# A decoder layer on one core: weight tiles in two halves, scores issued one head ahead, the residual read in four pieces

## The edit

1. **Halves.** A tile is loaded in two transfers of 512 KB (row blocks 0 to 7 and 8 to 15), each with a semaphore of its own. ACT rounds it and DVE subtracts it in two instructions each. PE waits for `wlo`'s first half ahead of row block 0 and for the second ahead of row block 8. SP loads a half as soon as the same half of tile n - 2 is split.
2. **Scores ahead.** In the head loop PE makes the scores of head h + 1 right after it has turned head h's probabilities, ahead of head h's values; DVE's score work of h + 1 stands ahead of its split. Before the first head PE runs 4 row blocks of the first merge gate, and ACT copies the last query tile out ahead of its split. The merge gates' two banks swap places. The head loops are unrolled.
3. **Branch and output tiles.** At the end of the branch tiles DVE makes the last `mL` ahead of its split, and ACT splits after its last `mH`.
4. **Paced residual.** POOL reads x1 in four pieces, each after three more `w_out` tiles, and then `hrow`.
5. **Squares.** ACT writes the squares of x1 to 16 blocks of their own (`xsq`, where `mH` lay) and no longer waits for PE. DVE adds them in a tree of four instructions (8, 4, 2, 1 blocks), and PE makes one sum over features instead of 16, within the third up tile. In this first pair of up tiles no split stands in the convolution. The second up tile follows the first at a distance of 4 blocks.
6. **Ends of the parts.** The split after a part's last up tile stands behind the last `aL` on both engines.
7. **`newc`.** In the last part PE turns the saved rows in five groups behind the down tiles 1 to 5.

```diff
@@ SP
-                if not first:
-                    sp.wait_ge(lo_ready, n - 1)
-                sp.dma_start(raw[:, slot, 0:kn, :], src).then_inc(loaded[slot], 16)
+                for w in range(2):
+                    if w * 8 >= kn:
+                        break
+                    if not first:
+                        sp.wait_ge(lo_ready, (n - 2) * 2 + (w + 1))
+                    rows = slice(8 * w, min(8 * w + 8, kn))
+                    sp.dma_start(raw[:, slot, rows, :], src[:, rows, :]).then_inc(loaded[slot][w], 16)
@@ POOL
-            po.dma_start(x1[:], xt_dram.rearrange("p (k t) -> p k t", k=KT)).then_inc(x1_in, 16)
+            for q in range(4):
+                po.wait_ge(used, N_OUT + 2 + 3 * q)
+                po.dma_start(x1[:, 4 * q:4 * q + 4, :], ...).then_inc(x1_in, 16)
@@ ACT
+            def split(n, half, slot):
+                act.wait_ge(loaded[slot][0], half * 16 + 16)
                 if not isinstance(n, int) or n >= 2:
                     act.wait_ge(used, n - 1)
+                act.activation(whi[:, slot, 0:8], raw[:, slot, 0:8], ACT.Copy).then_inc(hi_ready, 1)
+                act.wait_ge(loaded[slot][1], half * 16 + 16)
+                act.activation(whi[:, slot, 8:16], raw[:, slot, 8:16], ACT.Copy).then_inc(hi_ready, 1)
...
-                split_after(n)
+                if m < N_A - 1:
+                    split_after(n)
                 act.wait_ge(used, n + 1)
                 act.activation(kvq[:, m, :], ps[:, m % 2, 0:T], ACT.Copy).then_inc(free[m % 2], 1)
...
-                if k >= 2:
-                    act.wait_ge(x_add, k - 1)
-                act.activation(sq[:, k % 2, :], x1[:, k, :], ACT.Square).then_inc(x_sq, 1)
+                act.activation(xsq[:, k, :], x1[:, k, :], ACT.Square).then_inc(x_sq, 1)
@@ DVE
+                for w in range(2):
+                    rows = slice(8 * w, 8 * w + 8)
+                    dve.wait_ge(hi_ready, n * 2 + (w + 1))
+                    TT(wlo[:, slot, rows], raw[:, slot, rows], whi[:, slot, rows].bitcast(F32), ALU.subtract
+                       ).then_inc(lo_ready, 1)
...
+            head_scored(0)
+            for h in range(HEADS):
+                for qt in range(2):
+                    weighted(...)
+                if h < HEADS - 1:
+                    head_scored(h + 1)
+                gate_step(h % 2, h // 2)
+                head_low(h)
...
+            def square_sum(half):
+                dve.wait_ge(x_sq, KT)
+                if half < 8:
+                    dve.wait_ge(x_add, {4: 1, 2: 2, 1: 3}[half])
+                TT(xsq[:, 0:half, :], xsq[:, 0:half, :], xsq[:, half:2 * half, :], ALU.add).then_inc(x_add, 1)
...
+                                square_sum(8)
+                                split_after(n0)
+                                square_sum(4)
+                                square_sum(2)
+                                square_sum(1)
+                                split_after(n0 + 1)
                                 root_rows()
-                                split_after(n0)
...
+                        if final(j, par, 1):
+                            split_after(n0 + 2 * cnt - 1)
@@ PE
+                    if w in (0, 8):
+                        pe.wait_ge(lo_ready, n * 2 + (w // 8 + 1))
...
+            for h in range(HEADS):
+                par, m = h % 2, h // 2
+                if h == 0:
+                    merge_gate(par, m, 1)
+                    scores(h)
+                    merge_gate(par, m, 2)
+                else:
+                    head_values(h - 1)
+                    if h == 1:
+                        pe.wait_ge(free[1], N_A // 2)
+                    merge_gate(par, m, 1)
+                    merge_gate(par, m, 2)
+                turned_probs(h, 0)
+                merge_gate(par, m, 3)
+                turned_probs(h, 1)
+                if h < HEADS - 1:
+                    scores(h + 1)
+            head_values(HEADS - 1)
...
                     pe.wait_ge(hist_ok, 4)
-                    gemm(n0 + 2, n0 % 2, ps[:, up_bank(1, 0), 0:T], hH, hL, all16)
+                    gemm(n0 + 2, n0 % 2, ps[:, up_bank(1, 0), 0:T], hH, hL, all16[:12], done=False, stop=False)
+                    pe.wait_ge(x_add, 4)
+                    product(ps[:, 7, 0:T], c_("mean_d"), xsq[:, 0, :]).then_inc(mean_ps, 1)
+                    gemm(n0 + 2, n0 % 2, ps[:, up_bank(1, 0), 0:T], hH, hL, all16[12:], start=False)
                     pe.wait_ge(mean_v, 2)
...
+                        if part == 2 and isinstance(j, int) and 0 < 2 * j + u <= 5:
+                            rows_out(2 * j + u - 1)
```

More of the change, by code:

```diff
@@ L769, in _ @@
             scaled_q(0)
+            split_after(N_MG - 1)
             for g in range(GROUPS):
@@ L931, in merged @@
                     m, c = j * 2 + v, N_AB + v + 2
-                    if last:
+                    if not last:
+                        split(j * 2 + c, j + c // 2, c % 2)
+                    elif v == 0:
                         split_after(N_AB + m)
-                    else:
-                        split(j * 2 + c, j + c // 2, c % 2, j + 1)
                     act.wait_ge(mg_mix, m + 1)
@@ L1035, in turn @@
                             square(j * 2 + u, u, j)
-                    turns(act, KT // 2 - 1, turn)
+                            if isinstance(j, int) and 0 < 2 * j + u <= 5:
+                                rows_out(2 * j + u - 1)
+                    for j in range(3):
+                        turn(j)
+                    with act.Fori(3, KT // 2 - 1) as j:
+                        turn(j)
                     for u in range(2):
@@ L1392, in turn @@
                     TT(mix[:, v, :], mix[:, v, :], mix2[:, v, :], ALU.add).then_inc(mg_mix, 1)
-                    split(m + (N_AB + 2), (N_AB + v) % 2)
+                    last = isinstance(j, int) and m == KT - 1
+                    if not last:
+                        split(m + (N_AB + 2), (N_AB + v) % 2)
                     dve.wait_ge(mg_hi, m + 1)
@@ L1674, in _ @@
             pe.wait_ge(gsel_ok, 1)
-            for par in range(2):
-                pe.wait_ge(free[par], N_A // 2)
+            pe.wait_ge(free[0], N_A // 2)
+            FIRST, SECOND = 4, 12
             def merge_gate(par, m, part=0, n=N_MG, bank=None):
@@ L1681, in merge_gate @@
                     pe.wait_ge(gs_rd[par], m)
-                tiles = (all16, all16[:12], all16[12:])[part]
-                gemm(m * 2 + (n + par), (N_MG + par) % 2, ps[:, 1 + 4 * par if bank is None else bank, 0:T], hH, hL,
-                     tiles, wait=(part < 2), done=(part != 1), start=(part < 2), stop=(part != 1))
+                k0, k1 = ((0, KT), (0, FIRST), (FIRST, SECOND), (SECOND, KT))[part]
+                gemm(m * 2 + (n + par), (N_MG + par) % 2, ps[:, 5 - 4 * par if bank is None else bank, 0:T], hH, hL,
+                     all16[k0:k1], done=(k1 == KT), start=(k0 == 0), stop=(k1 == KT))
@@ new lines, in scores @@
+            def scores(h):
+                g, par = h // HPG, h % 2
+                pe.wait_ge(q_ok, h + 1)
+                if h:
+                    pe.wait_ge(sc_rd, h * 2)
+                for qt in range(2):
+                    product(ps[:, 4, qt * NCMP:(qt + 1) * NCMP], qst[:, par, qt * P:qt * P + P], ckT[:])
+                for qt in range(2):
+                    nk = (qt + 1) * P
+                    q = qst[:, par, qt * P:qt * P + P]
+                    product(ps[:, 2 + qt, 0:nk], q, kvq[:, 4 + g, 0:nk])
+                    product(ps[:, 2 + qt, nk:2 * nk], q, kvq[:, 8 + g, 0:nk]).then_inc(sc_ps, 1)
@@ new lines, in head_values @@
+            def head_values(h):
+                g = h // HPG
+                if h:
+                    pe.wait_ge(ol_ok, h)
+                for qt in range(2):
+                    pe.wait_ge(pt_ok, h * 2 + (qt + 1))
+                    out = ps[:, 0, qt * P:qt * P + P]
+                    for br, col in enumerate((6 + g, 10 + g)):
+                        for kt in range(qt + 1):
+                            product(out, kvtok[:, kt, col * P:col * P + P], pT[qt][:, br * (qt + 1) + kt, :],
+                                    start=(br == 0 and kt == 0), stop=False)
+                    ins = product(out, cv[0:NCMP, :], pTc[0:NCMP, qt, :], start=False)
+                ins.then_inc(ov_ps, 1)
@@ L2033, in turn @@
                             pe.wait_ge(a_lo, i0)
-                            gemm(n0, n0 % 2, ps[:, 0, 0:T], aH, aL, tiles[-1:], wait=False, start=False)
+                            gemm(n0, n0 % 2, ps[:, 0, 0:T], aH, aL, tiles[-1:], start=False)
                         else:
                             gemm(j * 2 + (n0 + u), (n0 + u) % 2, ps[:, u, 0:T], aH, aL, tiles)
-                turns(pe, KT // 2, turn)
+                        if part == 2 and isinstance(j, int) and 0 < 2 * j + u <= 5:
+                            rows_out(2 * j + u - 1)
+                if part < 2:
+                    turns(pe, KT // 2, turn)
```

(5 more changed lines are left out.)

183 lines of the change are left out of this document (74 added, 109 removed).

## What the kernel has to compute

```python
h = rmsnorm(x, ln1)
(q_a, kvc, kvs, kvw, g_nsa, q_b, f_b, i_b, og_b, g_mrg) = split(h @ w_in)
o_a  = nsa_mixer(...)        # 8 heads: compressed, selected and window branch, softmax each
o_hg = hgrn2_chunked(...)    # 8 heads of a gated linear recurrence
mixed = (sigmoid(ga) * (o_a @ w_a) + sigmoid(gb) * (o_hg @ w_b)) @ w_o
x1 = x + rmsnorm(mixed, ln2)
u  = rmsnorm(x1, ln3) @ w_up         # 2048 -> 2 * 5632
c  = causal depthwise conv of width 3 over u
y  = x1 + rmsnorm((gelu(c_gate) * c_a) @ w_dn, ln4)
```

## The kernel as it stood

| | us |
|---|---|
| median of 3 runs | 2093.31 |
| lowest, highest | 2088.94, 2093.9 |
| the profiled execution: its own time | 2093.8 |
| its span in the profile | 2092.3 |

### Profiler output for the unedited kernel

How to read it: one execution, slowest core, us unless ns; L and a number is a source line. 1 busy time by engine, 2 the same in 40 slices (tenths; PEclk the granted TensorE clock), 3 DMA queues, 4 the chain that set the end, 5 groups by cost and what they waited for, 6 DMA issues and landing times.

```text
span 2092.3 us, 34830 instructions
## 1 busy us (share of the span) xinstructions
PE 2000.6 (96%) x13559; PEld 1947.4 (93%) x13559; DVE 1073.8 (51%) x1704; ACT 816.9 (39%) x1094; POOL 142.1 (7%) x215
## 2 busy tenths in 40 slices
PE   5999999998999999999998999999999999999897
PEld 4999988898899999999997999999999999999896
DVE  3322453332466666555337666634666643466565
ACT  5331454332334444443345444322343432344343
POOL 2520200221000000010000000000000000000000
PEclk9999999999999999999998999999999999999998
DMA  7898534667446555677652555555555555555452
GB/s 207 207 272 202 140 101 110 177 169 244 125 124 162 142 137 141 174 202 207 154 151 71 151 154 146 140 155 146 152 150 145 156 141 145 156 142 158 114 141 93
DMA packets 534853, 324.63 MB, mean 155 GB/s; under 512 B 9169, under 2 KB 523650, under 8 KB 534008
## 3 DMA queue, kind: packets, MB, share of 16 engines
q1 hardware_dynamic: 517184, 272.12, 49.2%
q0 software_dynamic: 12304, 45.49, 7.2%
q10 hardware_dynamic: 5288, 5.94, 0.9%
HBM read 305.01 MB, written 22.04 MB: 156 GB/s over the span
## 4 chain that ended last, share of the span: by engine, by line
PE 83%; DVE 7%; ACT 4%; DMA 3%; issue 2%; ACTq 0%; SPq 0%; POOL 0%; DVEq 0%; POOLq 0%
PE ps L1557 75%; PE ps L1548 6%; DVE wlo L1061 2%; ACT whi L624 2%; DMA raw<-in_w_in 2%; DVE orn L1251 1%; DMA raw<-in_w_out 1%; DMA xtok<-in_x_sample 1%; PE ps L1574 0%; DVE prob L1142 0%; DVE nmax L1145 0%; DVE acc L1535 0%; PE ps L1709 0%; DVE prob L1162 0%; DVE acc L1542 0%
## 5 line engine op out<-in xcount | busy, mean ns | idle before, releaser
L1061 DVE TENSOR_TENSOR wlo<-raw,whi 128x2048 fp32r<-128x2048 f32 x252 | 577.6, 2292 | 697.7 <-ACT whi L624 697.7
L1557 PE MATMUL ps<-hH,whi 128*128 128x320 f32 x2752 | 876.9, 319 | 14.6 <-DVE hL L1432 5.6
L1557 PE MATMUL ps<-hL,whi 128*128 128x320 f32 x2752 | 856.0, 311 | 0.0
L1557 PE MATMUL ps<-hH,wlo 128*128 128x320 f32 x2752 | 855.8, 311 | 0.0
L624 ACT ACTIVATE whi<-raw 128x2048 fp32r<-128x2048 f32 x253 | 484.0, 1913 | 643.4 <-PE ps L1557 575.8
L1557 PEld LDWEIGHTS ps<-hH,whi 128*128 128x128 f32 x2752 | 522.7, 190 | 29.0 <-issue 17.1
L1557 PEld LDWEIGHTS ps<-hL,whi 128*128 128x128 f32 x2752 | 523.0, 190 | 2.2 <-issue 0.6
L1557 PEld LDWEIGHTS ps<-hH,wlo 128*128 128x128 f32 x2752 | 521.9, 190 | 0.0
L1557 PE MATMUL ps<-aH,whi 128*128 128x320 f32 x704 | 218.1, 310 | 2.6 <-DVE aL L1500 2.6
L1557 PE MATMUL ps<-aL,whi 128*128 128x320 f32 x704 | 217.6, 309 | 0.0
L1557 PE MATMUL ps<-aH,wlo 128*128 128x320 f32 x704 | 217.5, 309 | 0.0
(11 more groups left out here) (295 smaller groups left out, 1788.6 us busy)
## 6 DMA issues: line engine op xcount, KB each, us to landing
raw<-in_w_up SPq DMA_DIRECT2D x88, 1024.0 KB, 5.7
raw<-in_w_in SPq DMA_DIRECT2D x85, 1024.0 KB, 5.8
raw<-in_w_down SPq DMA_DIRECT2D x32, 1024.0 KB, 5.9
raw<-in_w_out SPq DMA_DIRECT2D x16, 1024.0 KB, 5.9
raw<-in_w_down SPq DMA_DIRECT2D x16, 768.0 KB, 5.0
w_buf<-in_cmp_w SPq DMA_DIRECT2D x32, 256.0 KB, 6.0
raw<-in_w_branch_a SPq DMA_DIRECT2D x16, 512.0 KB, 4.1
raw<-in_w_branch_b SPq DMA_DIRECT2D x16, 512.0 KB, 5.3
```

The source lines that it names most:

```text
L1061: TT(wlo[:, slot], raw[:, slot], whi[:, slot].bitcast(F32), ALU.subtract).then_inc(lo_ready, 1)
L1557: ins = pe.matmul(out, ww[:, slot, w, :], xx[:, k, :], start=(start and q == 0 and p_ == 0), stop=(stop and q == last and p_ == 2), skip_g ...
```

## A guess before measuring

PE was taken as the bound, busy for 2000.6 of 2092.3 us. Terms by place summed to 40.5 us, which from the profiled 2093.8 gave 2053.3, forecast as 2053, with a range of 2045 to 2070.

## Measured

The kernel now needs 1.8% less time.

The changed kernel took **2054.34 us** (median of 4 runs, 2053.92 to 2056.02) against 2093.59 for the kernel before (4 runs): a ratio of 0.9819, 95% interval 0.9806 to 0.9831. The profiled execution has an own time of 2056.02 and a span of 2054.4. Run again later beside other kernels, the same program took 2051.99 us (5 runs, 2047.48 to 2055.53; before 2094.63; ratio 0.9798, 0.9785 to 0.9811), and that profiled execution has a span of 2045.9. Over all nine runs the median is 2054.2. The forecast was 2053.

The account below looks back on a forecast made before the run.

Parts of the forecast that it names:

- The halves: Weight splits: ACT's half takes 1.03 us, DVE's 1.23; a chain through a split gets 0.8 shorter, or 1.9.
- no lead: Rival for the split chains: halves give no lead, so the 0.8 of every chain goes; 2065 us, chance 0.22.
- The pair costs the ring nothing: Weight loads: two 512 KB transfers have 16.5 and 18.9 us to land, against 12.7 before, so no cost.
- First scores and heads: Prompt's heads: 3.4 us from the `qst` wait and its low clock, 6.6 from stops for probabilities and `pTc`.
- Sample groups: Sample groups: 0.8 off each of two probability stops and the `oL` stop, 1.2 off `KTs`; 3.6 us.
- Recurrence and branch tiles: Recurrence: seven shorter L1251 waits, 3.6 us; branch tiles: one `wlo` wait gone and an earlier reciprocal, 1.5 us.
- w_out: Start of `w_out`: the `wlo` wait goes, 4.9 us, and the half clock behind it, 1.8; together 6.7.
- inside even the 12.7: Start of `w_out`: beside a 640 KB piece of x1 a load lands in 9.4 us, within the old 12.7 limit.
- Residual: Residual: of 7 us won at the third up tile, 2.9 are left at the fifth.
- Ends of parts: Ends of the first two parts: both stops go as the last `aL` comes 2.9 us earlier; 2.9 us.
- last part: End of the last part: idle time, transposes and first tile fall from 17.6 to 8.8 us; 8.3 taken.
- Better: Window copy's stop shrinks by 2.7 us, no new first-scores wait, sample groups' low clock goes: 2046 us, chance 0.10.

Follow-up runs that it names:

- whole_late: Changed kernel, with each tile rounded and subtracted whole in one instruction per engine and the window state copy late in eight pieces: 2072.98 us, ratio 0.9896.
- window_late: Changed kernel, with the window state copy issued behind the w_out stage in eight paced pieces: 2042.01 us, ratio 0.9759.
- experiment 2: Kernel before, with only each weight tile's load split into two transfers of 512 KB: 2099.53 us, ratio 1.0027.
- experiment 5: Changed kernel, with the head loops in their old order, scores behind the values of the head ahead: 2060.96 us, ratio 0.9842.
- experiment 3: Changed kernel, with the x1 read in one transfer at its old place instead of four paced pieces: 2058.03 us, ratio 0.9826.
- experiment 8: Changed kernel, with all of part 5 taken back, so PE sums the residual's squares as before: 2051.9 us, ratio 0.9789.
- squares_late: Changed kernel, with the window state copy late in eight pieces and the residual's squares summed by PE as before: 2044.13 us, ratio 0.9759.
- split_whole: Changed kernel, with ACT and DVE each treating a whole tile in one instruction, loads still in two transfers: 2085.46 us, ratio 0.9948.

## Afterwards

### Why the prediction was right, point by point

The time (2053 against 2054.3) is right, and so are most terms. That the sum meets the time so closely is in part luck: in the first trace the heads gave 2.3 us more than forecast and the sample groups 3.3 less, the residual 1.5 less. And the causes are less separate than my sum says.

- **The halves.** The sizes held: 1.05 us on ScalarE for 1.03, 1.22 on VectorE for 1.23. A stop behind a split got 0.93 us shorter (2.04 from start to start in `whole_late`, 1.11 in `window_late`), for my 0.8. The rival "no lead" asked for 12 us without halves, and I would have put 8 to 10 down to them; taking them out costs 31, with the copy in its place and without it. So the sum undervalued them by some 20 us, and came out even so, because it gave what hangs on them to other parts. These lean on the halves: the late split at the ends of the parts and `newc`'s place earn next to nothing without them (`whole_late` loses 11 of their 12 us). The heads don't; there only 0.9 is lost. Whether the paired loads, which cost 5 us on the kernel before (experiment 2), are part of the 31 is not shown. Taken back one at a time, the parts come to 31 + 7 + 6 + 4 + 3 + 0 = 51 us (halves, scores, `newc`, x1, ends, squares), more than the 40 that all bring together. So the terms overlap, which a sum by places does not show.
- **"The pair costs the ring nothing."** This step failed: alone on the kernel before, the pair costs 5 us. It held where I had looked for the danger (60 to 228 us, PE busy throughout). The Trainium skill, "DMA: Bandwidth & Descriptors", section "Bandwidth", asks for 1 MiB or more per transfer. Here a transfer of 512 KB lands in 4.7 us where one of 1 MB took 5.7, so the pair is not twice as slow; what shows, in one place of one trace, is lateness beside a bulk transfer.
- **First scores and heads: 10.0, measured 12.3.** The stop for `qst` and its low clock went, and the new wait at the first head is 1.1 us from start to start for the 1.3 forecast. Of the further 2.3 us my sum left out 1.3: it added 0.16 for each stop for the probabilities, but none for the eight for `pTc`. Another 0.2 is the new wait; the last 0.8 I can't name. That the order takes the probabilities holds, but so would the halves alone (experiment 5).
- **Sample groups: 3.6, measured 0.3 and 8.0.** The stops did what was said: 0.8 off each probability stop, `oL` from 2.2 to 1.2, `KTs` from 8.3 to 6.8. What I left out is that the clock of this stretch differs between executions of one program by more than the term (0.92 and 0.97, before 0.94).
- **Recurrence and branch tiles: 5.1, measured 5.4; `w_out`: 6.7, measured 6.8.** The latter holds, but by the pacing; "inside even the 12.7" was right for the pieces, and experiment 3 shows what one read would have kept: 2.2.
- **Residual: 2.9, measured 1.4 and 2.8.** The gain at the third up tile and its loss at the fifth came as worked out. From PE's sum for the norm of the output projection on, the third tile starts 7.2 us earlier than before (7 forecast) and the fifth 2.8 (2.9 forecast); the first trace has one more period of low clock behind it. PE waits 1.3 us for `rsu` at the fourth (1.3 forecast) and 2.6 for `wlo` at the fifth, from start to start. "What is late next is DVE" was right, but the sum put no price on the longer wait for `hL`, and experiment 8 adds that the old sums would have served as well.
- **Ends of parts: 2.9, measured 3.1; last part: 8.3, measured 8.8.** `newc`'s new place earns 5 of the latter, and halves with the late split the other 3.
- **"Better".** One run of nine (2047.48) came near its time of 2046, with less of the low clock in the sample groups; as medians only `window_late` and `squares_late`, with the copy moved, get there.

### What to carry to other kernels

Look for the bulk transfers that the loads must live beside, and pace or move them: here the single DRAM copy, which nobody waits for before the end, held 12 us, and to move it in eight pieces was one short edit (2042.0, the lowest median here). Cut in two what stands on a chain where an engine waits; a second cut brought nothing once these waits were gone. Take parts of a change back one at a time before you credit them: of the six taken back here one was worth nothing, and others lean on each other. Part 3 (the order at the branch and output tiles) was not taken back, so what it earns is not shown.

### What was not expected of the hardware

Two executions of one program differed by 8.5 us (2047.48 and 2056.02), with nearly the same stops; in the sample groups the mean granted clock was 0.92 in one trace and 0.97 in the other, and PE's busy time 171.3 and 163.7 us. A transfer of 512 KB, which takes 4.7 us by its line's median, took 23.4 (median of three) beside the 3968 KB copy in the changed kernel, and 26.9 at worst in `split_whole`, about as long as the copy itself (24). Whole tiles are late there too: 20.1 (median of three) in the kernel before.
